# Expert outputs: added into x's rows in DRAM by indirect DMA, instead of stored and gathered into x at the end

## The chip, the cores and the metric

The kernel runs on one core of a Trainium2 chip. The metric is the time of one execution in microseconds on the device; the time before is the median of three runs. The trace used here is of one profiled execution of the same program.

## The reference

Two layers over 512 tokens of width 1024, float32. Each layer adds a mixer's output to x and then a mixture of experts, and at the end x is normalized once more:

```python
for l in range(DEPTH):                                  # DEPTH = 2
    h = rmsnorm(x, norm1_g[l]);  proj = h @ w_in[l]     # attention, pooling, convolution from proj
    x = x + concat([y_a, y_b, y_c]) @ w_out[l]
    h2 = rmsnorm(x, norm2_g[l])
    x = x + hier_moe(h2, ...)     # 16 experts: gate and up 1024x512, silu, down 512x1024
return rmsnorm(x, final_g)        # each token goes to the 2 best experts of its best group
```

## The kernel before

x lies in SBUF as four tiles of 128 tokens (`x[:, tt, :]`). Weights stream from DRAM through one in-order queue, SP's. A piece is 512 KB. A layer has 24 pieces of `w_in`, 8 of `w_out` and 192 of expert weights (8 of gate and up, 4 of down for each of 16 experts). Pieces go to numbered slots: 0 to 11 are the `raw` buffer, 12 to 23 other parts of SBUF ("side" slots, of which four share one semaphore, so that a reader waits for all four), and 16 "deep" slots that serve once a layer. `load` (L363) waits until the slot's former piece has been used and then issues the DMA. The first 40 expert pieces of a layer follow `FIRST_SLOTS`; after them a ring of 24 slots is used. The last pieces of a layer (down of expert 15) lie in slots 4 to 7, where the pieces 0 to 3 of the next layer's `w_in` go too.

The experts of a layer run in order on TensorE: gate and up of expert e (L797), then down of expert e-1 (L816, for the last two experts L821). An expert holds up to 96 tokens. Its rows of h2 are gathered from DRAM by indirect DMAs on POOL's queue (L578), transposed on VectorE (L1687), and its gated output is copied out of PSUM by ScalarE (`y_rows`, L1164) into `ysb`. For experts 0 to 13 (`STORED`) POOL then stores `ysb` to `y_rows` in DRAM (`store`, L586: four DMAs of 96 KB, rows of 1 KB). The store of expert e-4 stands in POOL's program between the gathers of expert e. Experts 14 and 15 don't go through DRAM: their outputs are placed by products into PSUM (`last_sums`, L841 and L842), and VectorE adds those to x (`add_sum`, L1459).

When all stores have landed, POOL issues eight indirect DMAs, two for each tile of x (its tokens' first and second expert). Six gather with an add into x (L611, `compute_op=ALU.add`), two (`LATE`) gather plainly into other buffers, from which VectorE adds them (`add_late`, L1446). Then come the four `add_sum`, the squares on ScalarE (L1109), and the norm. In layer 0 the next layer's first four pieces of `w_in` are split into a high half by ScalarE (`hi`, L396) and a low half by VectorE (`lo`, L401). Before, all four `lo` stand ahead of the `add_sum`. On SP's queue piece 4 of the next layer's `w_in` waits until the last tile's gathers have landed (L467).

```python
for j in range(4):
    norm_lo(2 * l, (2 * j, 2 * j + 1))      # low half of the normed x, VectorE, L1483
```

Of the kernel before, what the change touches and what calls it, by code (L numbers as in the profile page):

```python
# [23 lines left out]
P = 128  # L24
# [36 lines left out]
FIRST_SLOTS = (*range(RAW + 6), *range(RING_E, FIRST), *range(RAW + 6, RING_E))  # L61
# [8 lines left out]
ZERO_ROW = STORED * CAP  # L70
# [4 lines left out]
LATE = 2  # L75
# [30 lines left out]
C_N = C_QUAD + 1  # L106
# [23 lines left out]
def trunk(nc, t, out):  # L130
    with ExitStack() as ctx:
# [31 lines left out]
        tab_over = sb("tab_over", [P, EXTRA], I32)  # L163
        tabf = sb("tabf", [P, 2 * E])
        warm = sb("warm", [P, 2 + 2 * DEPTH])
        yidx = sb("yidx", [P, 2, TOPE, TT], I32)
# [13 lines left out]
        h2d = [nc.dram_tensor(f"h2_rows{l}", (SEQ, D), F32, kind="Internal").ap() for l in range(DEPTH)]  # L180
        h2q = [rows.rearrange("t (q n) -> (t q) n", q=4) for rows in h2d]
# [30 lines left out]
        late_rows = [ar(A_L, D), ar(A_V, D)]  # L212
# [87 lines left out]
        yc_in = [sem(f"yc_in{tt}") for tt in range(TT)]  # L300
        ysum_ready, late_add = sem("ysum_ready"), sem("late_add")
# [219 lines left out]
        def _(pool):  # L521
# [30 lines left out]
            for l in range(DEPTH):  # L552
# [28 lines left out]
                def store(e):  # L581

                    pool.wait_ge(y_set, STORED * l + e + 1)
                    rows = yd[e * CAP:(e + 1) * CAP, :].rearrange("(s i) (c n) -> c i s n", s=SG, c=4)
                    for c in range(4):
                        pool.dma_start(rows[c], ysb[G * c:G * c + G, :].rearrange("i (s n) -> i s n", s=SG)).then_inc(y_stored, 16)  # L586

                for e in range(E):
# [3 lines left out]
                    gather(e, (SG - 1,))  # L592
                store(STORED - 2)
# [5 lines left out]
                if l == 0:  # L599
                    pool.wait_ge(y_zero, 16 * (1 + EXTRA))  # L600
                pool.wait_ge(y_stored, 64 * STORED * (l + 1))
                for tt, k in ((2, 0), (3, 0), (0, 0), (0, 1), (1, 0), (2, 1), (3, 1), (1, 1)):
                    at = bass.IndirectOffsetOnAxis(ap=yidx[:, 0, k, tt:tt + 1], axis=0)
                    if k and tt < LATE:
                        if tt:
                            pool.wait_ge(w_used, (l + 1) * PIECES_L - 8)
                        pool.indirect_dma_start(late_rows[tt], None, yd, at).then_inc(yc_in[tt], 16)
                        continue
                    if k:
                        pool.wait_ge(yc_in[tt], 32 * l + 16)  # L610
                    pool.indirect_dma_start(x[:, tt, :], None, yd, at, compute_op=ALU.add).then_inc(yc_in[tt], 16)  # L611
# [3 lines left out]
                with pool.If(extra > 0):  # L615
                    pool.wait_ge(late_add, LATE * (l + 1))
# [10 lines left out]
                    for k in range(TOPE):  # L627
                        if k:
                            pool.wait_ge(over[l].xg_in, 16 * (EXTRA + TT))
                        for tt in range(TT):  # L630
                            pool.indirect_dma_start(x[:, tt, :], None, yd, bass.IndirectOffsetOnAxis(ap=yidx[:, 1, k, tt:tt + 1], axis=0),
# [467 lines left out]
        def _(sc):  # L1099
# [268 lines left out]
        def _(ve):  # L1368
# [74 lines left out]
            def add_late(l, tt):  # L1443

                ve.wait_ge(yc_in[tt], 32 * (l + 1))
# [548 lines left out]
```

## Time and profile before

| | |
|---|---|
| median of three runs | 1169.62 us (1167.87 to 1170.56) |
| the profiled execution: its own time | 1169.02 us |
| its span, first to last instruction | 1167.2 us |
| TensorE busy | 1099.8 us, 94% of the span |
| VectorE, ScalarE, GpSimd busy | 533.6, 298.9, 207.4 us |
| DMA, mean over the span | 244 GB/s |
| granted clock of TensorE, mean | 0.975 |

Times in the trace count from the span's start. Layer 0's experts run from about 300 to 562 us, layer 1's from about 879 to 1142 us. TensorE is the engine that works nearly all the time. What a saving elsewhere is worth depends on where TensorE waits for it, so the stretches between the experts and the following norm, and the DMA's load beneath the experts, are read one by one.

### The profile page before, as it was taken

What the parts mean: (1) busy time and instruction counts of PE and PEld (TensorE: products, weight loads), DVE (VectorE), ACT (ScalarE), POOL (GpSimd) and SP (SyncE); (2) the same over time, 40 slices, a digit from 0 to 9 for tenths busy, and PEclk for the clock granted to TensorE, in tenths of its full rate; (3) what the DMA queues carried; (4) which work ended last, traced back from release to release, by engine and by line L of the source; (5) the groups of instructions that cost most, each with busy time, mean ns of one, the idle gap of its engine ahead of it and who ended that gap; (6) DMA issues with size and microseconds to landing.
All of it is one profiled execution on the core that took longest, in us unless ns stands there. A gap on an engine that the chain in (4) does not pass through costs nothing. (4 is left out here: it accounts for less than half of the span.)

```text
span 1167.2 us, 27605 instructions
## 1 busy us (share of the span) xinstructions
PE 1099.8 (94%) x12160; PEld 865.8 (74%) x12160; DVE 533.6 (46%) x1237; ACT 298.9 (26%) x572; POOL 207.4 (18%) x277
## 2 busy tenths in 40 slices
PE   8999998999899999999589999989998999999994
PEld 7866885688687978786378668847886899788952
DVE  5997997435211201110369889964352112111114
ACT  5234238522000010000242341484320000100002
POOL 4200000000332333322200000000012333233231
PEclk9999999999999999999889999999989999999997
DMA  9832211127979999999924122011299799999996
GB/s 344 266 123 86 73 36 55 49 97 296 400 267 368 403 402 403 401 406 366 296 106 126 55 87 83 30 38 55 90 345 400 267 399 403 403 402 403 405 333 173
DMA packets 87655, 284.27 MB, mean 244 GB/s; under 512 B 11888, under 2 KB 11952, under 8 KB 87520
## 3 DMA queue, kind: packets, MB, share of 16 engines
q1 hardware_dynamic: 71040, 237.60, 53.6%
q0 software_dynamic: 16480, 44.75, 12.0%
q8 instruction: 99, 1.62, 0.6%
q14 instruction: 36, 0.29, 0.1%
HBM read 259.23 MB, written 23.07 MB: 242 GB/s over the span
## 5 line engine op out<-in xcount | busy, mean ns | idle before, releaser
L1694 DVE SCALAR_TENSOR_TENSOR arena<-ps,gslot,arena 128x128 f32<-128x128 f32 x96 | 27.8, 344 | 409.2 <-ACT arena L1157 409.2
L797 PE MATMUL ps<-raw,arena 128*32 128x256 f32 x2880 | 166.8, 385 | 9.6 <-DVE arena L1687 8.8
L797 PEld LDWEIGHTS ps<-raw,arena 128*32 128x32 f32 x2880 | 133.0, 111 | 38.7 <-DVE arena L1687 9.1
L797 PE MATMUL ps<-arena 128*32 128x256 f32 x2784 | 160.6, 379 | 0.6 <-issue 0.3
L797 PEld LDWEIGHTS ps<-arena 128*32 128x32 f32 x2784 | 129.2, 110 | 27.2 <-issue 6.0
L578 POOL DMA_INDIRECT gain<-h_rows,tab x96 | 93.9, 978 | 278.4 <-DVE arena L1687 226.1
L420 PE MATMUL ps<-a_hi,w_hi 128*128 128x512 f32 (+1 forms) x304 | 121.4, 399 | 2.8 <-DVE w_lo L401 2.1
L422 PE MATMUL ps<-a_hi,w_lo 128*128 128x512 f32 (+1 forms) x304 | 118.7, 390 | 0.0
L421 PE MATMUL ps<-a_lo,w_hi 128*128 128x512 f32 (+1 forms) x304 | 118.7, 390 | 0.0
L1157 ACT ACTIVATE arena<-ps 128x384 f32<-128x384 f32 x32 | 15.7, 491 | 346.9 <-PE ps L797 346.9
L396 ACT ACTIVATE w_hi<-raw 128x1024 fp32r<-128x1024 f32 (+1 forms) x64 | 65.3, 1023 | 141.9 <-PE ps L422 130.6
L1510 DVE SCALAR_TENSOR_TENSOR arena<-arena,chan 128x512 f32<-128x512 f32 x120 | 90.0, 750 | 3.3
L401 DVE TENSOR_TENSOR w_lo<-raw,w_hi 128x1024 fp32r<-128x1024 f32 (+1 forms) x64 | 74.8, 1172 | 34.9 <-ACT w_hi L396 34.5
L586 POOL DMA_DIRECT2D y_rows<-arena x112 | 63.4, 582 | 100.8 <-ACT arena L1164 100.7
L420 PEld LDWEIGHTS ps<-a_hi,w_hi 128*128 128x128 f32 (+1 forms) x304 | 56.3, 185 | 30.2 <-issue 15.8
L420 PE MATMUL ps<-w_hi,a_hi 128*128 128x512 f32 x192 | 75.1, 391 | 0.0
L527 POOL DMA_DIRECT2D gain<-in_norm_g x2 | 1.1, 554 | 415.3 <-PE ps L959 415.3
L422 PE MATMUL ps<-w_hi,a_lo 128*128 128x512 f32 x192 | 74.7, 389 | 0.0
L421 PE MATMUL ps<-w_lo,a_hi 128*128 128x512 f32 x192 | 74.7, 389 | 0.0
L816 PE MATMUL ps<-arena,pw 128*32 128x256 f32 x1152 | 68.2, 386 | 3.4 <-DMA arena<-in_w_dn 3.4
L642 PE MATMUL ps<-cst 128*128 128x128 f32 x392 | 54.9, 301 | 15.1 <-DVE x_sb L1459 15.1
L816 PE MATMUL ps<-raw,arena 128*32 128x256 f32 x1152 | 67.3, 379 | 0.0
(235 smaller groups left out, 1506.5 us busy)
## 6 DMA issues: line engine op xcount, KB each, us to landing
raw<-in_w_gu SPq DMA_DIRECT2D x120, 512.0 KB
arena<-in_w_gu SPq DMA_DIRECT2D x116, 512.0 KB
raw<-in_w_dn SPq DMA_DIRECT2D x64, 512.0 KB
arena<-in_w_dn SPq DMA_DIRECT2D x52, 512.0 KB
raw<-in_w_in SPq DMA_DIRECT2D x40, 512.0 KB
y_rows<-arena POOLq DMA_DIRECT2D x112, 96.0 KB
deep<-in_w_gu SPq DMA_DIRECT2D x20, 512.0 KB, 12.9
raw<-in_w_out SPq DMA_DIRECT2D x16, 512.0 KB
```

The costliest lines, as they stand in the source:

```text
L396: nc.scalar.activation(split_slot(w_hi, k, w), at_slot(slot_of[n], w), ACT.Copy).then_inc(w_hi_set, 1)
L401: nc.vector.tensor_tensor(split_slot(w_lo, k, w), at_slot(slot_of[n], w), split_slot(w_hi, k, w).bitcast(F32), ALU.subtract).then_inc(w_lo ...
L420: nc.tensor.matmul(o, lh, rh, start=start, stop=False)
L421: nc.tensor.matmul(o, lh, rl, start=False, stop=False)
L422: return nc.tensor.matmul(o, ll, rh, start=False, stop=stop)
L578: pool.indirect_dma_start(xg[:, s * QC:(s + 1) * QC], None, h2q[l], bass.IndirectOffsetOnAxis(ap=tab[:, s, e:e + 1], axis=0)).then_inc(xg_ ...
L586: pool.dma_start(rows[c], ysb[G * c:G * c + G, :].rearrange("i (s n) -> i s n", s=SG)).then_inc(y_stored, 16)
L642: T.matmul(ps[:, bank, 3 * P:4 * P], left, right, start=True, stop=True)
L797: mm = T.matmul(o, rows, piece[:, :, c * P:(c + 1) * P], start=b == 0, stop=b == 7)
L816: mm = T.matmul(ps[G * c:G * c + G, D_BANK + s, 0:QC], act, piece[:, c // 2, c % 2 * QC:(c % 2 + 1) * QC], start=b == 0, stop=b == 3)
L1510: V.scalar_tensor_tensor(out=acc[:, m, :], in0=src, scalar=w, in1=acc[:, m, :], op0=ALU.mult, op1=ALU.add).then_inc(conv_tap, 1)
L1694: ins = V.scalar_tensor_tensor(out=slu[:, s, :], in0=hidden(e, 1)[:, s, :], scalar=gslot[:, s, e:e + 1], in1=slu[:, s, :], op0=ALU.mult, o ...
```

## The change

`store` no longer writes expert rows to `y_rows`. It adds them by three indirect DMAs (128 rows of 1 KB each) with an add straight into a copy of x in DRAM, `xd[l]`, at rows given by `tab_out`. That table is `tab`, with empty places sent to spare rows behind x; VectorE makes it in `spare_rows`, three instructions. POOL writes x to `xd[l]` with four plain DMAs of 512 KB right behind the three gathers of expert 0, and after the last add it reads x back with four plain DMAs. `add_late`, the late buffers and the index table of the first choice are gone. Each add waits for the adds of the expert before.

The next layer's `w_in` pieces go to slots moved by four: 0 to 3 into slots 8 to 11, last used by gate and up of expert 14, 4 to 7 into 0 to 3, 8 to 11 into 4 to 7. `FIRST_SLOTS` is turned likewise. SP's wait for the gathers is removed. Of the four `lo`, one stays ahead of the `add_sum`; three move behind the first three pairs of `norm_lo`.

```diff
-FIRST_SLOTS = (*range(RAW + 6), *range(RING_E, FIRST), *range(RAW + 6, RING_E))
+FIRST_SLOTS = (*range(4, RAW), *range(4), *range(RAW, RAW + 6), *range(RING_E, FIRST), *range(RAW + 6, RING_E))
-LATE = 2
+LO_AHEAD = 1
+        xd = [nc.dram_tensor(f"x_rows{l}", (SEQ + CAP, D), F32, kind="Internal").ap() for l in range(DEPTH)]
+        xq = [rows.rearrange("t (q n) -> (t q) n", q=4) for rows in xd]
@@ slots
-                slot = k % RAW
+                slot = (k + 4) % RAW
@@ SP
-                        if l and g == 1 and j == 0:
-                            sp.wait_ge(yc_in[TT - 1], 32 * l)
@@ POOL
+                    for rows in xd:
+                        pool.dma_start(rows[SEQ:SEQ + CAP, :], zeros[0:CAP]).then_inc(y_zero, 16)
...
                 def store(e):
+                    if e == 0:
+                        pool.wait_ge(tab_out_set, l + 1)
+                        for tt in range(TT):
+                            pool.wait_ge(x_moved[tt], 32 * l + 16)
+                        if l == 0:
+                            pool.wait_ge(y_zero, 16 * (1 + EXTRA + DEPTH))
                     pool.wait_ge(y_set, STORED * l + e + 1)
-                    rows = yd[e * CAP:(e + 1) * CAP, :].rearrange("(s i) (c n) -> c i s n", s=SG, c=4)
-                    for c in range(4):
-                        pool.dma_start(rows[c], ysb[G * c:G * c + G, :].rearrange("i (s n) -> i s n", s=SG)).then_inc(y_stored, 16)
+                    if l or e:
+                        pool.wait_ge(y_stored, 16 * SG * (STORED * l + e))
+                    for s in range(SG):
+                        pool.indirect_dma_start(xq[l], bass.IndirectOffsetOnAxis(ap=tab_out[:, s, e:e + 1], axis=0),
+                                                ysb[:, s * QC:(s + 1) * QC], None, compute_op=ALU.add).then_inc(y_stored, 16)
...
                     gather(e, (SG - 1,))
+                    if e == 0:
+                        for tt in range(TT):
+                            pool.dma_start(xd[l][tt * P:(tt + 1) * P, :], x[:, tt, :]).then_inc(x_moved[tt], 16)
...
-                for tt, k in ((2, 0), (3, 0), (0, 0), (0, 1), (1, 0), (2, 1), (3, 1), (1, 1)):
-                    (eight indirect gathers, six with an add into x)
+                pool.wait_ge(y_stored, 16 * SG * STORED * (l + 1))
+                for tt in range(TT):
+                    pool.dma_start(x[:, tt, :], xd[l][tt * P:(tt + 1) * P, :]).then_inc(x_moved[tt], 16)
@@ ScalarE, y_rows(l, e)
-                    sc.wait_ge(y_stored, 64 * (STORED * l + e))
+                    sc.wait_ge(y_stored, 16 * SG * (STORED * l + e))
@@ VectorE
             def sum_ready(l, tt):
-                if tt < LATE:
-                    ve.wait_ge(late_add, LATE * l + tt + 1)
-                else:
-                    ve.wait_ge(yc_in[tt], 32 * (l + 1))
+                ve.wait_ge(x_moved[tt], 32 * (l + 1))
                 ve.wait_ge(ysum_ready, TT * l + tt + 1)
+            def spare_rows(l):
+                link(V.tensor_tensor(spare[:], cst[:, C_SPARE:C_SPARE + SG].unsqueeze(2).to_broadcast([P, SG, E]), tab[:], ALU.subtract))
+                link(V.scalar_tensor_tensor(out=spare[:], in0=gslot[:], scalar=0.0, in1=spare[:], op0=ALU.is_equal, op1=ALU.mult))
+                V.tensor_tensor(tab_out[:], spare[:], tab[:], ALU.add).then_inc(tab_out_set, 1)
@@ extras: five small instructions that made yidx[:, 0] are removed
@@ the norm's low halves
                     norm_lo(2 * l, (2 * j, 2 * j + 1))
                     if l == 0:
                         lo(ve, n0 + j)
+                    elif j + LO_AHEAD < AHEAD:
+                        lo(ve, n0 + j + LO_AHEAD)
@@ end of a layer
-                    for tt in range(LATE):
-                        add_late(l, tt)
@@ next_lo
-                        for j in range(AHEAD):
+                        for j in range(LO_AHEAD):
```

## Rows read from the trace of the kernel before

**Rows 1.** Timeline, layer 0's end, VectorE, ScalarE, TensorE: start, us, instruction, idle before.

```profile
577.75 1.23 DVE L1446 TENSOR_TENSOR x_sb<-arena,x_sb 128x1024 f32<-128x1024 f32 x1 [12.17 <-DMA arena<-y_rows,yidx]
578.90 4.62 DVE L401 TENSOR_TENSOR w_lo<-raw,w_hi 128x1024 fp32r<-128x1024 f32 x4
...
594.54 5.36 DVE L1483 SCALAR_TENSOR_TENSOR a_lo<-ps,gcol,a_hi 128x512 fp32r<-128x512 f32 x8 [2.18 <-ACT a_hi L1149]
...
566.83 1.06 ACT L396 ACTIVATE w_hi<-raw 128x1024 fp32r<-128x1024 f32 x1 [3.39 <-DMA raw<-in_w_in]
...
579.05 1.28 ACT L1104 ACT_TABLE_LOAD   x1
...
584.69 1.06 ACT L1109 ACTIVATE arena<-x_sb 128x1024 f32<-128x1024 f32 x1 [4.14 <-DVE x_sb L1459]
...
584.71 3.78 PE L642 MATMUL ps<-cst 128*128 128x128 f32 x16 [15.11 <-DVE x_sb L1459]
```

**Rows 2.** Timeline, layer 1's end, VectorE, TensorE and POOL.

```profile
1152.03 1.22 DVE L1446 TENSOR_TENSOR x_sb<-arena,x_sb 128x1024 f32<-128x1024 f32 x1 [4.67 <-DMA arena<-y_rows,yidx]
1153.17 2.48 DVE L1459 TENSOR_TENSOR x_sb<-ps,x_sb 128x1024 f32<-128x1024 f32 x2
...
1145.69 0.50 PE L841 MATMUL ps<-a_hi 96*128 96x512 f32 x1 [0.18 <-DVE a_lo L1707]
...
1119.65 2.20 POOL L586 DMA_DIRECT2D y_rows<-arena  x4 [16.66 <-ACT arena L1164]
...
1138.81 1.55 POOL L611 DMA_INDIRECT x_sb<-y_rows,yidx  x1 [0.30 <-issue]
```

**Rows 3.** Timeline of SP's queue at layer 0's end: weight pieces issued.

```profile
528.82 10.14 SPq L371 DMA_DIRECT2D raw<-in_w_dn  x8
557.20 60.77 SPq L371 DMA_DIRECT2D raw<-in_w_in  x18
```

**Rows 4.** Timeline, TensorE waiting for down pieces of expert 13, both layers.

```profile
532.66 5.39 PE L816 MATMUL ps<-arena,pw 128*32 128x256 f32 x96 [1.38 <-DMA arena<-in_w_dn]
...
1111.43 7.07 PE L816 MATMUL ps<-arena,pw 128*32 128x256 f32 x96 [1.98 <-DMA arena<-in_w_dn]
```

**Rows 5.** Windows: length, then PE, PEld, DVE, ACT, POOL, clock, DMA share, GB/s.

```profile
331.00:363.00 32.00, 32.00 (x591) 25.32 (x593) 4.85 (x14) 3.02 (x5) 10.47 (x14) 1.00 0.71 250
600.00:620.00 20.00, 20.00 (x90) 16.54 (x89) 11.74 (x16) 5.33 (x6) 0.00 (x0) 1.00 0.15 42
908.00:940.00 32.00, 32.00 (x596) 27.68 (x587) 4.85 (x14) 2.58 (x4) 10.79 (x15) 1.00 0.77 278
1083.00:1099.00 16.00, 16.00 (x297) 15.68 (x294) 2.43 (x7) 1.29 (x2) 3.29 (x5) 1.00 1.03 406
1112.00:1114.00 2.00, 2.00 (x28) 1.32 (x22) 0.00 (x0) 0.00 (x0) 0.00 (x0) 0.52 1.05 419
```

**Rows 6.** DMA queues in 970 to 1000 us: packets, MB, share of 16 engines.

```profile
q1 hardware_dynamic: 3160, 10.43, 88.1%
q0 software_dynamic: 672, 1.57, 13.8%
```

**Rows 7.** DMA queues in 1127 to 1153 us, the eight gathers of layer 1.

```profile
q0 software_dynamic: 1152, 4.19, 76.2%
```

**Rows 8.** DMA queues in 563 to 569 us, gathers of layer 0 beside weights.

```profile
q0 software_dynamic: 213, 0.80, 68.1%
q1 hardware_dynamic: 213, 0.79, 36.0%
```

**Rows 9.** Timeline of POOL: stores of experts 0 and 12, layer 1.

```profile
910.27 2.30 POOL L586 DMA_DIRECT2D y_rows<-arena  x4 [1.96 <-ACT arena L1164]
...
1100.21 2.21 POOL L586 DMA_DIRECT2D y_rows<-arena  x4 [11.88 <-ACT arena L1164]
```

**Rows 10.** Timeline of VectorE, layer 1's start: rows of expert 1, then expert 0's product.

```profile
886.45 0.45 DVE L1687 STREAM_TRANSPOSE arena<-gain 128x256 f32<-128x256 f32 x1 [2.12 <-DMA gain<-h_rows,tab]
...
892.48 0.87 DVE L1694 SCALAR_TENSOR_TENSOR arena<-ps,gslot,arena 128x128 f32<-128x128 f32 x3 [4.92 <-ACT arena L1157]
```

More of the change, by code:

```diff
@@ L69 @@
 STORED = E - LAST
-ZERO_ROW = STORED * CAP
+ZERO_ROW = 0
 SUM_BANK = (2, 4, 6, 0)
@@ L105 @@
 C_QUAD = C_SEL + 20
-C_N = C_QUAD + 1
+C_SPARE = C_QUAD + 1
+C_N = C_SPARE + SG
 RW_COLS = 64
@@ L163, in trunk @@
         tab_over = sb("tab_over", [P, EXTRA], I32)
+        tab_out = sb("tab_out", [P, SG, E], I32)
+        spare = sb("spare", [P, SG, E])
         tabf = sb("tabf", [P, 2 * E])
         warm = sb("warm", [P, 2 + 2 * DEPTH])
-        yidx = sb("yidx", [P, 2, TOPE, TT], I32)
+        yidx = sb("yidx", [P, TOPE, TT], I32)
         e2k = sb("e2k", [P, TOPE, TT])
@@ L299, in trunk @@
             sem(n) for n in ("lasthot_set", "put_ready", "put_set", "ylast_hi", "ylast_lo"))
-        yc_in = [sem(f"yc_in{tt}") for tt in range(TT)]
-        ysum_ready, late_add = sem("ysum_ready"), sem("late_add")
+        x_moved = [sem(f"x_moved{tt}") for tt in range(TT)]
+        ysum_ready, tab_out_set = sem("ysum_ready"), sem("tab_out_set")
         x_moe, out_done = sem("x_moe"), sem("out_done")
@@ L597, in _ @@
                 store(STORED - 1)
-                if l == 0:
-                    pool.wait_ge(y_zero, 16 * (1 + EXTRA))
-                pool.wait_ge(y_stored, 64 * STORED * (l + 1))
-                for tt, k in ((2, 0), (3, 0), (0, 0), (0, 1), (1, 0), (2, 1), (3, 1), (1, 1)):
[L603 to L611, printed above, removed]
+                pool.wait_ge(y_stored, 16 * SG * STORED * (l + 1))
+                for tt in range(TT):
+                    pool.dma_start(x[:, tt, :], xd[l][tt * P:(tt + 1) * P, :]).then_inc(x_moved[tt], 16)
                 pool.wait_ge(ovx_set, l + 1)
@@ L615, in _ @@
                 with pool.If(extra > 0):
-                    pool.wait_ge(late_add, LATE * (l + 1))
                     pool.wait_ge(over[l].tab_step, TABLES)
@@ L630, in _ @@
                         for tt in range(TT):
-                            pool.indirect_dma_start(x[:, tt, :], None, yd, bass.IndirectOffsetOnAxis(ap=yidx[:, 1, k, tt:tt + 1], axis=0),
+                            pool.indirect_dma_start(x[:, tt, :], None, yd, bass.IndirectOffsetOnAxis(ap=yidx[:, k, tt:tt + 1], axis=0),
                                                     compute_op=ALU.add).then_inc(over[l].xg_in, 16)
@@ L1441, in add_mixed @@
                 ve.wait_ge(x_mixed, 8 * l + 2 * (tt + 1))
-            def add_late(l, tt):
-                ve.wait_ge(yc_in[tt], 32 * (l + 1))
-                V.tensor_tensor(x[:, tt, :], late_rows[tt], x[:, tt, :], ALU.add).then_inc(late_add, 1)
             def sum_ready(l, tt):
-                if tt < LATE:
-                    ve.wait_ge(late_add, LATE * l + tt + 1)
-                else:
-                    ve.wait_ge(yc_in[tt], 32 * (l + 1))
+                ve.wait_ge(x_moved[tt], 32 * (l + 1))
                 ve.wait_ge(ysum_ready, TT * l + tt + 1)
@@ L1621, in extras @@
                     link(V.scalar_tensor_tensor(out=R["ex"], in0=R["count"], scalar=float(q), in1=R["ex"], op0=ALU.is_gt, op1=ALU.add))
-                V.scalar_tensor_tensor(out=R["b2"], in0=e2k[:], scalar=float(CAP), in1=p2k[:], op0=ALU.mult, op1=ALU.add)
-                V.tensor_scalar(R["c2"], e2k[:], float(STORED), None, ALU.is_lt)
                 link(V.tensor_tensor_scan(R["cum"], cst[:, C_ONE:C_ONE + E], R["ex"], 0.0, ALU.mult, ALU.add))
-                link(V.scalar_tensor_tensor(out=R["c2"], in0=p2k[:], scalar=float(CAP), in1=R["c2"], op0=ALU.is_lt, op1=ALU.mult))
                 V.tensor_tensor(first_of[:], R["cum"], R["ex"], ALU.subtract)
                 V.tensor_copy(ovx[:, EXTRA:EXTRA + 1], R["cum"][:, E - 1:E])
-                link(V.scalar_tensor_tensor(out=R["c2"], in0=R["b2"], scalar=float(-ZERO_ROW), in1=R["c2"], op0=ALU.add, op1=ALU.mult))
-                V.tensor_scalar(yidx[:, 0], R["c2"], float(ZERO_ROW), None, ALU.add)
                 link(V.tensor_tensor(R["cmp"], R["cum"].unsqueeze(1).to_broadcast([P, EXTRA, E]),
@@ L1664, in over_rows @@
                 step(V.scalar_tensor_tensor(out=R["d2"], in0=R["b2"], scalar=float(OVER_ROW - ZERO_ROW - E * P), in1=R["d2"], op0=ALU.add, op1=ALU.mult))
-                V.tensor_scalar(yidx[:, 1], R["d2"], float(ZERO_ROW), None, ALU.add)
+                V.tensor_scalar(yidx[:], R["d2"], float(ZERO_ROW), None, ALU.add)
                 for k in range(TOPE):
@@ L1776, in _ @@
                 if l == 0:
-                    ve.wait_ge(y_zero, 16 * (1 + EXTRA))
+                    ve.wait_ge(y_zero, 16 * (1 + EXTRA + DEPTH))
                 for v, (h, b) in enumerate(DOTS):
@@ L1891, in _ @@
                 rows_t(l, 1)
+                spare_rows(l)
                 last_choice()
@@ L1935, in _ @@
                     last_y(l, 1)
-                    for tt in range(LATE):
-                        add_late(l, tt)
                     next_lo()
@@ L1955, in shape_constants @@
     c[:, C_QUAD] = np.arange(P) // G
+    c[:, C_SPARE:C_SPARE + SG] = 4 * (SEQ + G * np.arange(SG) + np.arange(P)[:, None] % G) + np.arange(P)[:, None] // G
     c[:, C_TOK:C_TOK + TT] = np.arange(SEQ).reshape(TT, P).T
```

1 line of the change is left out of this document (removed).

## The prediction

> **What bounds the kernel now.** I read the chain that ended last first: apart from the mixer it is TensorE's expert products, then two stretches that no product fills, one behind each layer's experts. The timelines of these two show what ends last there. Behind layer 0, TensorE is idle for 15.11 us until VectorE's `add_sum` gives x; VectorE itself waited 12.17 us for the second late gather, which landed at 577.75, and then did four low halves (4.62 us) before its first `add_sum` could begin [rows 1]. Behind layer 1 the late gather landed at 1152.03 and the first `add_sum` began at 1153.17, while TensorE had begun its last sums at 1145.69 [rows 2]. So the gathers set both ends: a change that makes x ready earlier wins there, down to what is late next.
>
> Then the windows, for the DMA beneath the experts. There is a hole early in each layer's experts (a share of 0.71 at 331 to 363 and of 0.77 at 908 to 940), and full load (1.03, 406 GB/s) towards the end [rows 5]. The reader is to see that this load already stops TensorE: it waited 1.38 us in layer 0 and 1.98 us in layer 1 for the down pieces of expert 13 [rows 4]. So from the hole to that landing the DMA engines have no slack at all, and every microsecond of engine time added between them comes out at the experts' end. The expert stage is bound by TensorE and DMA together.
>
> **What goes, behind layer 0.** The landing of the gathers no longer counts. Late next is ScalarE. It was free for `hi` at 566.83 - 3.39 = 563.44 and waited for the next layer's first piece [rows 1], which SP issued only at 557.20 though it had been free since 528.82 + 10.14 = 538.96 [rows 3]. In the new slots these four pieces can be issued from 538.96 on, 24 us before ScalarE wants them. ScalarE then does four `hi` (1.03 each, 4.1), the table load (1.28) and a small activation (0.2), and is at the first square at 569.1, against 584.69 [rows 1]. VectorE needs one `lo` (1.15) after 564.3, so its first `add_sum` runs at 565.8, ahead of ScalarE. Gain: 584.69 - 569.1 = 15.5 us.
>
> The three moved `lo` (3 x 1.15) stand between pairs of `norm_lo` (2 x 0.67 = 1.34 [rows 1]). A step of VectorE there becomes 2.5 us. TensorE's twelve projection products of a step take 12 x 20 / 90 = 2.7 us at the pace of 600 to 620 [rows 5]. They are hidden, by 0.2 us a step; were that cover gone, they would cost up to 3.5 us.
>
> **Behind layer 1.** Sums of tile 0 are in PSUM four products after 1145.69, at 1147.0. The first `add_sum` can start there, against 1153.17 [rows 2]. The remaining three follow as before (tile 3's sums were in at 1150.5; its turn would come at 1152.4). Gain: 6.1 us. In both places x must be back by then. In layer 1: copy at 1119.4, three adds issued at 1.55 + 0.3 us each to 1125 [rows 2], landing some 6.4 us on, as the last stores did in the chain, 1131; four reads of 2.1 MB in 5.3 us at 400 GB/s and some 3 us of issue and landing, 1140. Slack 7 us. In layer 0 the reads share the engines with `w_in` pieces 4 to 11, and equal bytes went through both queues in such a mix [rows 8], so 2.1 MB take 10.5 us: 552 to 563, ahead of 565.8. Slack 3 us.
>
> **What is added beneath the experts.** Each layer writes x once more, 2.1 MB, 5.3 us of DMA, behind expert 0's gathers. Against full load at 1.03 the holes of [rows 5] have (1.03 - 0.71) x 32 = 10 us free in layer 0 and (1.03 - 0.77) x 32 = 8 us in layer 1: hidden, and 5.3 us a layer if not. Gathers of expert 1 queue behind it. Their last transpose was at 886.45; 3 to 4 us later is 890, ahead of 892, and VectorE idles 4.92 us there [rows 10]. A loss at this place would also be swallowed, since the landing of expert 13's pieces comes later anyway. Pieces 40 to 43 now wait for expert 1's use instead of expert 0's, some 11 us; they are needed 40 us later, and the backlog with x's write in it keeps the engines busy until then. `spare_rows` (three instructions near 0.3 us) lies in the 4.92 us; the five removed instructions lay ahead of a DMA wait: both nothing. Two zero writes of 0.4 MB near 50 us have 18 us until their reader. POOL spends 5.2 instead of 2.2 us on a store; the gather queued behind it is 3 us later and has over 15 us until gate and up need it.
>
> The price is the add itself. Plain rows of 1 KB take 13.8% x 30 / 1.57 = 2.64 us of engine time per MB [rows 6]. The eight gathers of layer 1 took 76.2% x 26 = 19.8 us for 4.19 MB [rows 7]; the two plain ones are 1.05 MB, 2.8 us, so the six with an add took 17.0 us for 3.15 MB, 5.4 per MB. The same sum over layer 0's gathers (queue shares from 549 to 580) gives 5.1. An add costs 2.45 to 2.77 us per MB more. It is real loss, not waiting: beside weights, 1.59 MB passed in 6 us, 265 GB/s, at full shares [rows 8]. A store is 4 x 96 KB = 0.393 MB, so an expert costs 0.96 to 1.09 us more; I take 1.02.
>
> The adds that count are those between the hole and the landing of expert 13's pieces. Stores come every 15.8 us (910.27 for expert 0, 1100.21 for expert 12) [rows 9]; 0 and 1 fall into the hole, 13 comes after: 11 a layer. 11 x 1.02 = 11.2 us, twice 22.4.
>
> A longer stall also costs clock. After the 1.98 us wait the granted clock stood at 0.52, the lower of its two levels of 1.2 and 2.4 GHz [rows 5], and expert 13's down took 7.07 us; after the 1.38 us wait it took 5.39 [rows 4]. Layer 0, with its longer wait, will look like layer 1: 1.7 us.
>
> Sum: 22.4 + 1.7 - 15.5 - 6.1 = +2.5 us. The profiled execution has 1169.02 (its span 1167.2 and 1.8 around it), giving 1171.5; the median of the runs lies 0.6 above it, giving 1172.1.
>
> The bounds: the add's destination is now DRAM and its rows 1 KB; no row shows that. Below, it could cost no more than a store: 0, and the sum is -21.6 (no longer stall then, so no clock term). Above, the extra could be a fixed time for each row: (5.4 - 2.52) us x 16 / 244 rows of 4 KB in a MB is 0.19 us of one engine for a row (2.52 is the weights' 88.1% x 30 / 10.43 [rows 6]), and 384 rows on 16 engines make 4.5 us an expert, 99 for both layers, +79. Against the upper end speaks that 1 KB rows already travel together: the 14 DMAs of [rows 6] have 672 packets, of which 14 x 16 carry no data, so 448 for 1.57 MB, 3.5 KB each.
>
> Two rules of the Trainium skill pull apart here. "DMA: Bandwidth & Descriptors" (SDMA does more than copy) lists the add as a unit inline with the data stream, and its fit of a transfer's time by bytes has no term for it; by this alone the sum would be -21.6. "Collectives: The Full Stack" (The bandwidth ceiling) says that a reduce reads two sources over one ring and so runs at half the rate; that is 2.64 us per MB extra, and +2.9 in place of +2.5. The trace's 5.1 to 5.4 against 2.64 agrees with the second.
>
> **Rivals.**
>
> *The add is cheap.* With both reads overlapped, or SBUF as the source the quicker one, c us an expert instead of 1.02 gives 22c - 21.6: 1148 at 0, 1159 at 0.5, 1166 at 0.8. For it: the price was read on gathers into SBUF. Against it: [rows 8].
>
> *The add is dear.* A fixed part per row, or reading the destination in DRAM, stalls an engine. Above 1.3 us an expert it decides: 1178 at 1.3, 1194 at 2, 1249 at 4.5. TensorE would then wait in most experts from the middle of a layer on.
>
> *x comes back late.* If the last adds need 16 us to land (the longest of the gathers), the readback in layer 0 ends near 573 instead of 563 and costs 7 us, in layer 1 3 us: 1182.
>
> *The hole doesn't hold x's write.* 5.3 us a layer at most, 1183; counted with the one before.
>
> **How the numbers follow.** A measurement of this kernel can't tell less than about 0.2%, 2.3 us, from no change. My case (the add at about double, 0.8 to 1.3 us an expert, 1167 to 1178) has 0.47: of it 0.03 faster, 0.21 same, 0.23 slower. The cheap add 0.31, all but 0.01 faster. The dear add 0.14 and the late readback with the hole 0.08, both slower. Together: faster 0.33, same 0.22, slower 0.45. The range 1152 to 1190 leaves out the lowest end of the cheap add and the upper part of the dear one, some 0.15. Mine alone is 1167 to 1178.
>
> **What would show it.** In the profile after: first square of layer 1's first norm some 0 us after TensorE's last sum instead of 15 (first gain); first `add_sum` at the end 1.4 us after the last sums begin; the software queue's time per MB near twice 2.64 in the stores' part; weights per 30 us down from 10.4 to about 9.8 MB; TensorE waiting for weights some 11 us a layer, first in the later half. The prediction is wrong if the software queue's time per MB stays near 2.6 or goes far beyond 5.4, or if `add_sum` waits for `x_moved`.

## The result, and the profile after

The change makes the kernel slower: a median of 1178.87 us over three runs (1177.07 to 1179.82) against 1169.62, a ratio of 1.0079 with a 95% interval of 1.0052 to 1.0106. The forecast was 1172.1 with a range of 1152 to 1190. The profiled execution after took 1177.07 us, its span is 1175.3. The two spans differ by 8.1 us, and the account below is made between them. The medians differ by 9.3: the execution that was profiled is the fastest of the three.

I cut each trace at the same four places and subtracted. "Expert stretch" runs from the first gate and up product of a layer to the end of its last sum. The places in brackets are those in the kernel after.

| | before | after | difference |
|---|---|---|---|
| expert stretch, layer 0 | 269.61 | 284.56 (299.90 to 584.46) | +14.9 |
| last sum to layer 1's first projection product | 26.49 | 10.85 (to 595.31) | -15.6 |
| layer 1's mixer, norms and router | | | -1.0 |
| expert stretch, layer 1 | 271.21 | 287.02 (877.71 to 1164.73) | +15.8 |
| last sum to the end of the span | 16.54 | 10.57 | -6.0 |
| sum | | | +8.1 |

Both gains behind the experts came out as forecast. The loss beneath them, forecast as 12.9 (the adds and a slower clock) and 11.2, is 14.9 and 15.8. First the gains: the timeline of the kernel after at layer 0's end (VectorE, ScalarE, GpSimd, TensorE) and at layer 1's end; it answers to [rows 1, 2].

```profile
580.93 2.48 DVE L1455 TENSOR_TENSOR x_sb<-ps,x_sb 128x1024 f32<-128x1024 f32 x2 [0.43 <-PE ps L846]
...
578.19 3.90 ACT L400 ACTIVATE w_hi<-raw 128x1024 fp32r<-128x1024 f32 x4
582.10 1.28 ACT L1108 ACT_TABLE_LOAD   x1
583.40 0.20 ACT L1108 ACTIVATE warm<-warm 128x1 f32<-128x1 f32 x1
583.51 1.04 ACT L1113 ACTIVATE arena<-x_sb 128x1024 f32<-128x1024 f32 x1
...
567.24 2.24 POOL L616 DMA_DIRECT2D x_sb<-x_rows  x4 [7.50 <-DMA x_rows<-arena,tab_out]
...
586.48 3.68 PE L646 MATMUL ps<-cst 128*128 128x128 f32 x16 [2.02 <-DVE x_sb L1455]
...
1161.21 2.48 DVE L1455 TENSOR_TENSOR x_sb<-ps,x_sb 128x1024 f32<-128x1024 f32 x2 [1.80 <-PE ps L846]
```

The releaser at the head of `add_sum` has changed. It was VectorE's own queue behind a DMA; now it is TensorE's last sums (L846) in both layers, and no wait for `x_moved` shows. TensorE's wait of 15.11 us for x is now 2.02. ScalarE is what sets the first square: four `hi`, the table load and the small activation stand end to end up to 583.51.

Now the loss. These are TensorE's long waits for weights in the timeline of the kernel after; they answer to [rows 4].

```profile
509.44 8.06 PE L820 MATMUL ps<-arena,pw 128*32 128x256 f32 x96 [5.02 <-DMA arena<-in_w_dn]
546.10 6.82 PE L820 MATMUL ps<-arena,pw 128*32 128x256 f32 x96 [2.69 <-DMA arena<-in_w_dn]
...
1087.75 7.07 PE L820 MATMUL ps<-arena,pw 128*32 128x256 f32 x96 [4.28 <-DMA arena<-in_w_dn]
1126.39 6.80 PE L820 MATMUL ps<-arena,pw 128*32 128x256 f32 x96 [5.67 <-DMA arena<-in_w_dn]
```

With the shorter ones, waits for weights add up to 9.92 us in layer 0 (1.38 before) and 12.48 in layer 1 (1.98 before). Behind a wait the same 96 products take 6.8 to 8.1 us where they took 5.39 before at expert 13 in layer 0 (5.4 to 5.8 us at experts without a stall). Against 5.39 that is 4.1 us in layer 0 (2.67 + 1.43) and 3.1 in layer 1 (1.68 before). Windows of the kernel after show the clock and the DMA's load (the last numbers are clock, DMA share, GB/s):

```profile
331.00:363.00 32.00, 32.00 (x584) 28.58 (x583) 5.09 (x14) 2.58 (x4) 15.37 (x12) 1.00 0.92 308
...
509.00:513.00 4.00, 3.56 (x36) 1.98 (x40) 0.00 (x0) 0.00 (x0) 0.31 (x1) 0.50 1.03 406
513.00:517.00 4.00, 4.00 (x64) 2.28 (x60) 0.00 (x0) 0.00 (x0) 0.00 (x0) 0.76 1.02 400
```

The clock is at 0.50, the lower of its two levels, in the 4 us behind the wait of 5.02 us. The first row is the hole of layer 0: its share rose from 0.71 to 0.92. That alone doesn't say that x's write filled it: the run without that write, below, has a share of 0.91 in the same place (334 to 366 us of its trace). By the trace's packet records x's rows moved at 296 to 310 us, at full shares; what they can have pushed into the hole is weights.

Next, what held the weights up. The DMA queues in 970 to 1000 us of the kernel after, to set against [rows 6] (packets, MB, share of the 16 engines):

```profile
q1 hardware_dynamic: 2790, 10.05, 85.1%
q0 software_dynamic: 959, 1.31, 19.4%
```

The software queue moved less (1.31 MB against 1.57) and took more of the engines. The profile's page counts packets by size. Its line of all packets, before:

```profile
DMA packets 87655, 284.27 MB, mean 244 GB/s; under 512 B 11888, under 2 KB 11952, under 8 KB 87520
```

And after:

```profile
DMA packets 94599, 285.05 MB, mean 243 GB/s; under 512 B 11472, under 2 KB 22288, under 8 KB 94464
```

Between 512 B and 2 KB there were 64 packets; there are 10816 now, and the 28 stored experts (14 a layer) with 384 rows of 1 KB each make 10752. Each added row travels in a packet of its own.

To price one set, the three adds of an expert, I took the stretch 370 to 530 us, where the engines are full. The software queue there in the kernel before:

```profile
q0 software_dynamic: 3323, 7.70, 12.6%
```

After:

```profile
q0 software_dynamic: 5553, 7.45, 21.0%
```

With the adds of four experts a layer left (an experiment below, as are the next three):

```profile
q0 software_dynamic: 1487, 3.72, 6.7%
```

With the adds doubled:

```profile
q0 software_dynamic: 8299, 9.91, 30.4%
```

Added without an index:

```profile
q0 software_dynamic: 5654, 7.38, 20.8%
```

Scattered without an add:

```profile
q0 software_dynamic: 2592, 7.08, 11.4%
```

The third has almost nothing but the experts' gathers: 6.7% x 160 = 10.7 us for 3.72 MB. Taken off the others, it leaves the stores:

| | engine time | MB | us per MB |
|---|---|---|---|
| plain stores (before) | 9.4 | 3.98 | 2.4 |
| scattered with add (after) | 22.9 | 3.73 | 6.1 |
| the same, doubled | 37.9 | 6.19 | 6.1 |
| added without index | 22.6 | 3.66 | 6.2 |
| scattered without add | 7.5 | 3.36 | 2.2 |

An add costs 6.1 - 2.4 = 3.7 us per MB more, or 1.46 us for an expert's 0.393 MB, and eleven of them 16 us a layer. The subtraction takes the same gathers from every run, though their experts follow each other at different paces. The packet records of the same stretch in the kernel after need no subtraction: 3766 packets of 1024 bytes took 23.8 us of the sixteen engines for 3.86 MB, 6.2 per MB, 101 ns a packet; the plain packets of 4096 bytes in this queue took 168 ns (166 before), 2.5 to 2.6 per MB. So the add's price is 3.6 to 3.7 either way, and a plain scatter (2.5 by its packets) is not cheaper than a plain store.

### The profile page after: what moved, and what is told of

It is laid out like the page before. It is cut to its first block and busy times, and to the rows that moved or that the text cites. A ratio compares the mean times of both kernels' runs of the same rounds, so it can differ in the third digit from the quotient of the medians.

```text
span 1175.3 us, 27600 instructions
## 1 busy us (share of the span) xinstructions
PE 1106.6 (94%) x12160; PEld 843.4 (72%) x12160; DVE 532.3 (45%) x1229; ACT 298.3 (25%) x572; POOL 263.4 (22%) x251
## 5 line engine op out<-in xcount | busy, mean ns | idle before, releaser
L801 PE MATMUL ps<-raw,arena 128*32 128x256 f32 x2880 | 169.0, 387 | 11.6 <-issue 6.6
L801 PEld LDWEIGHTS ps<-raw,arena 128*32 128x32 f32 x2880 | 125.8, 112 | 50.4 <-issue 16.1
L597 POOL DMA_INDIRECT x_rows<-arena,tab_out x84 | 132.2, 1573 | 128.3 <-ACT arena L1168 111.2
L801 PEld LDWEIGHTS ps<-arena 128*32 128x32 f32 x2784 | 121.9, 110 | 39.4 <-issue 9.3
L820 PE MATMUL ps<-arena,pw 128*32 128x256 f32 x1152 | 73.3, 409 | 18.1 <-DMA arena<-in_w_dn 18.1
L820 PEld LDWEIGHTS ps<-arena,pw 128*32 128x32 f32 x1152 | 49.1, 118 | 40.6 <-issue 24.3
L424 PEld LDWEIGHTS ps<-a_hi,w_hi 128*128 128x128 f32 (+1 forms) x304 | 56.3, 185 | 30.1 <-issue 15.8
```

Of the source, the lines that this page charges most:

```text
L424: nc.tensor.matmul(o, lh, rh, start=start, stop=False)
L597: pool.indirect_dma_start(xq[l], bass.IndirectOffsetOnAxis(ap=tab_out[:, s, e:e + 1], axis=0), ysb[:, s * QC:(s + 1) * QC], None, compute_ ...
L801: mm = T.matmul(o, rows, piece[:, :, c * P:(c + 1) * P], start=b == 0, stop=b == 7)
L820: mm = T.matmul(ps[G * c:G * c + G, D_BANK + s, 0:QC], act, piece[:, c // 2, c % 2 * QC:(c % 2 + 1) * QC], start=b == 0, stop=b == 3)
```

## The experiments

### Without the add

```diff
-    ysb[:, s * QC:(s + 1) * QC], None, compute_op=ALU.add).then_inc(y_stored, 16)
+    ysb[:, s * QC:(s + 1) * QC], None).then_inc(y_stored, 16)
```

> The changed kernel with the scatters of expert rows as plain writes, without the add (left out: the sum in x's rows; a row keeps the last value written). Same 84 DMAs, same 1 KB rows, same table. In the changed kernel the software queue takes 23.2% of 16 engines for 1.57 MB in 410 to 440 us where before took 13.8%: 1.41 us more for each expert's rows. Theory: it is the add (a second read for each row) that costs this. Then the share falls back to about 14%, both experts' stretches shorten by about 15 us each, and the kernel takes 1178.9 - 22 x 1.41 = about 1148. Rival: it is the shape, one packet for each 1 KB row instead of one for about four: then the share stays near 23% and the time at 1179. In between the two share the cost.

1208.37 us, ratio 1.0317 (1.0279 to 1.0354), slower than any theory had it. The DMA side did what the theory of the add says: the packets under 2 KB are back at 11536, 2.2 us per MB (2.5 by its packets), and TensorE waits for no weights at all. Yet the stretches are 302.3 and 300.9 us. Windows of this run around one scatter (issued 427.26 to 430.8) show a new thing:

```profile
426.00:430.00 4.00, 4.00 (x69) 2.99 (x69) 0.00 (x0) 0.80 (x1) 2.13 (x3) 1.00 1.00 359
430.00:433.00 3.00, 2.06 (x10) 0.32 (x8) 0.00 (x0) 0.00 (x0) 1.79 (x2) 1.00 0.92 309
433.00:437.00 4.00, 3.82 (x72) 3.08 (x76) 0.00 (x0) 0.00 (x0) 0.00 (x0) 1.00 1.04 414
```

For 3 us TensorE starts 10 products (69 in the 4 us ahead), at full clock, with its weights there; its timeline puts the idle time down to "issue", that is, to nothing that the profile shows. It happens in both layers from the end of each set's third scatter on, for some 3 us behind the first twelve sets of a layer and 2 behind the last two. The add's share of the cost is therefore not read from this run's time, only from its queue rows. The cause of the crawl stays open.

### Without x's write beneath the experts

Zeros are put into x's copies early, and x isn't written behind expert 0's gathers. So x itself is missing from what is read back.

```diff
-                    if e == 0:
-                        for tt in range(TT):
-                            pool.dma_start(xd[l][tt * P:(tt + 1) * P, :], x[:, tt, :]).then_inc(x_moved[tt], 16)
```

> The changed kernel without the write of x to DRAM beneath the experts (left out: x itself in the rows read back; they start from zeros written near 50 us instead, 8 more DMAs of 512 KB there). Theory, as predicted: the write lies in the hole of the DMA's load and costs nothing that comes out at the end: 1177 to 1179. Rival: the 2.1 MB a layer push all later weights back, 5.3 us a layer: 1168, with the experts' stretches 5 us shorter each.

1173.80 us, ratio 1.0034 (1.0021 to 1.0048). The expert stretches are 284.49 and 285.43: as after in layer 0, 1.6 us shorter in layer 1, with waits for weights of 10.22 and 11.01. The profiled span, 1175.4, is that of the kernel after. But that execution is the slowest of the run's ten, and 2.9 us of its span lie ahead of layer 0's experts (its first product there is at 302.78, after's at 299.90). The write costs 0 to 1.6 us a layer by the traces and some 5 us in all by the medians (the two intervals don't overlap), where 10.6 would be its engine time. Half hidden is what the medians say; which of the two is nearer stays open. The time lies below my first figure and above the rival's.

### The old slots

```diff
-FIRST_SLOTS = (*range(4, RAW), *range(4), *range(RAW, RAW + 6), *range(RING_E, FIRST), *range(RAW + 6, RING_E))
+FIRST_SLOTS = (*range(RAW + 6), *range(RING_E, FIRST), *range(RAW + 6, RING_E))
-                slot = (k + 4) % RAW
+                slot = k % RAW
```

> The changed kernel with the slots of before (first slots and w_in's), SP's wait still gone. Theory: the next layer's first pieces can only be issued when expert 15's down has used slots 4 to 7, some 6 to 8 us before the sums end; ScalarE waits for them beside the readback of x, and the first square comes 1 to 5 us later: 1180 to 1184. Experts' stretches unchanged. Rival: turning the first slots, which lets pieces 40 to 43 wait for expert 1's use, costs lead beneath the experts; then these stretches shorten by some us each and the kernel is not slower, or faster, than 1178.9.

1181.73 us, ratio 1.0098 (1.0073 to 1.0123), within the expectation. Last sum to first projection product is 11.6 us instead of 10.85: ScalarE waited 0.81 us for the fourth piece. The stretches are 285.46 and 288.45, about 1 us longer each. The two intervals overlap, so what the slots are worth is under what was measured here.

### The slots and the moved low halves on the kernel before

The kernel before with both, and with SP's wait for the gathers (L467) taken out, as in the change.

```diff
-                        if l and g == 1 and j == 0:
-                            sp.wait_ge(yc_in[TT - 1], 32 * l)
...
+LO_AHEAD = 1
...
+                    elif j + LO_AHEAD < AHEAD:
+                        lo(ve, n0 + j + LO_AHEAD)
```

> The kernel before with only the other parts of the change: the moved slots, SP's wait for the gathers removed, and three low halves moved into the norm. Stores and gathers as before. Theory: these parts cost nothing and give what is theirs behind layer 0: the weights no longer share the engines with the late gathers until 577.75 (in layer 1, without weights, the last gather lands 11.3 us after its issue instead of 16.3), some 5 us, and three low halves less ahead of the sums, 3.4 us: 1161. The experts' stretches stay as before, within 1 us, which puts all of the loss on the scatters. Rival: the slots cost beneath the experts, then 1165 to 1170.

1170.34 us, ratio 1.0014 (0.9997 to 1.0030): no gain. Its stretches, 270.84 and 270.52, are those of before (1.2 more, 0.7 less), so nothing of the loss comes from the slots. VectorE's timeline tells where the gain went:

```profile
583.04 1.22 DVE L1445 TENSOR_TENSOR x_sb<-arena,x_sb 128x1024 f32<-128x1024 f32 x1 [12.35 <-DMA arena<-y_rows,yidx]
584.18 1.22 DVE L402 TENSOR_TENSOR w_lo<-raw,w_hi 128x1024 fp32r<-128x1024 f32 x1
```

The gather landed at 583.04 instead of 577.75, since, as I read it, more pieces of `w_in` now ran beside it. That used up the gain of the three low halves. So I put SP's wait back, and changed nothing else:

> The kernel before with the new slots and with three of the low halves moved into the norm, as in the run before of this kind, but with SP's wait for the first gathers kept ahead of the second group of w_in pieces. Theory: that run gained nothing because pieces 4 to 11 ran beside the gathers and made the last one land at 583.0 instead of 577.8. With the wait kept the last gather lands at 573 to 578, one low half follows it instead of four (3.5 us less), and the first square is at 577 to 581 instead of 584.7: 1161 to 1166. Rival: the gathers are slow by their own packets, whatever runs beside them, and the moved low halves are made up by something else: 1169 to 1171.

1164.24 us, ratio 0.9969 (0.9951 to 0.9987), as expected. The same row of VectorE:

```profile
575.92 1.23 DVE L1447 TENSOR_TENSOR x_sb<-arena,x_sb 128x1024 f32<-128x1024 f32 x1 [7.71 <-DMA arena<-y_rows,yidx]
```

A wait that looks like a brake in SP's queue was worth 7 us to the last gather, and 5 to 6 to the kernel.

### Fewer adds: the slope downwards

```diff
+KEPT = (0, 1, 12, 13)
...
+                    if e not in KEPT:
+                        return
                     for s in range(SG):
                         pool.indirect_dma_start(xq[l], ...
```

> The kernel after, with the adds of experts 2 to 11 left out (their rows never reach x, so that part of the output is missing); experts 0, 1, 12 and 13 still add. Everything else, x's write, the readback, the slots, is kept. Theory: the whole loss beneath the experts is DMA engine time of the adds. Then only one add (expert 12's) lies in the full part, the stretch from the first gate product to the last sums goes back to about 270 us in both layers (284.6 and 287.0 after), the waits for weights to about 2 us, and the time is 1177 - 29 = 1148. Rival: something else of the change (x's write in the hole, the order of the pieces, GpSimd's time) makes a good part of it: stretches of 278 or more and 1162 or more.

1143.27 us, ratio 0.9796 (0.9766 to 0.9825), 5 below the theory's figure. Both stretches are 268.51, TensorE waits for no weights, and the transitions are the short ones. So x's write, the readback, the slots and the moved low halves cost nothing that shows where the adds are out: without these adds there is no loss. It doesn't follow that x's write is free beside fourteen adds, where the engines have no slack; the run without it says up to 5 us. The stretches are 1.1 and 2.7 us shorter than before, which had ten plain stores there too.

### Doubled adds: the slope upwards

```diff
+                    for s in range(SG):
+                        pool.indirect_dma_start(xq[1 - l], (the same rows, with the add) ...
```

> The kernel after, with each expert's three adds issued a second time, into the other layer's copy of x (so layer 1's readings of it are wrong). Theory of engine time: 1.41 us an expert is what the add takes of the sixteen engines beyond plain stores, but a second set takes all of its own time, 0.232 x 30 / 2 = 3.5 us by the share of 410 to 440 us. Eleven to thirteen such sets a layer make 38 to 45 us, 1177 + 80 = 1257 (1250 to 1270), and TensorE waits for weights in most experts from the middle of a layer. Rival: the engines are shared well and the price is mainly a row's latency on one queue, which a second set hides: 1200 or less.

1237.44 us, ratio 1.0583 (1.0553 to 1.0612), between the theory and its rival. The stretches grew by 26.6 us (311.19) and 25.1 (312.12). The theory was right and its number wrong: the 3.5 us that I took for a set included the gathers' share of the queue. By the table above a set takes 6.1 x 0.393 = 2.4 us, and eleven take 26. A set's engine time is the same doubled. Another 6.2 us came behind layer 0, where last sum to first projection product is 17.01 us: VectorE now waited for the readback (3.73, 2.26 and 0.58 us ahead of three of its adds), which is the prediction's "x comes back late" at a heavier load. (The second copy is overwritten or not read, so the wrong readings that the expectation speaks of don't arise.)

### The add without the scatter

Each expert's rows are added by four direct transfers into consecutive rows of x's copy, so that they reach wrong tokens.

```diff
-                    for s in range(SG):
-                        pool.indirect_dma_start(xq[l], ..., compute_op=ALU.add).then_inc(y_stored, 16)
+                    rows = xd[l][e % 5 * CAP:(e % 5 + 1) * CAP, :].rearrange("(s i) (c n) -> c i s n", s=SG, c=4)
+                    for c in range(4):
+                        pool.dma_start(rows[c], ysb[G * c:G * c + G, :].rearrange("i (s n) -> i s n", s=SG), accum_op=ALU.add).then_inc(y_stored, 16)
```

> The kernel after, with each expert's rows added by four direct transfers into consecutive rows of x's copy (in the form of the kernel before's stores, with the add), and not scattered by index: the rows land at wrong places. It parts the add from the scatter. Theory: the price belongs to the add, which sends each 1 KB row by itself: small packets stay near 22000, the software queue's share in 410 to 440 us stays near 23%, stretches 284 to 287 and 1174 to 1180. Rival: the index breaks rows apart (each row a packet because each has its own address) and the add alone is cheap: share 14 to 16%, stretches near 272, 1150 to 1155.

The time, 1699.22 us (ratio 1.4537, 1.4506 to 1.4569), says nothing of the add: with other values in x, layer 1's router overfilled an expert, and the kernel went through its long branch for the overflow (TensorE's products rise from 12160 to 13016, and SP loads weights again). The expert stretches end ahead of that branch, and they are 284.93 and 288.01, those of the kernel after to within 1 us; the price is 6.2 us per MB. The index costs nothing that shows; the add costs all. Its page has 10816 packets between 512 B and 2 KB, as after. Together with the first experiment: it is the add that sends each row in a packet of its own.

### The low halves back ahead of the norm

```diff
-LO_AHEAD = 1
+LO_AHEAD = 4
```

> The kernel after with the three low halves back ahead of the norm (four in one go, as before the change). Theory: they lie beside TensorE's sums and ScalarE's table load there, VectorE is free for them only behind its last adds, so the first square is late by at most 3.5 us and, since VectorE was idle while ScalarE made its high halves, by about 1: 1178 to 1181. Rival: all 3.5 us count, 1182; or the low halves inside the norm had cost TensorE its cover there, and this run is faster than after by 1 to 2: 1176.

1179.40 us, ratio 1.0089 (1.0071 to 1.0107), as the first theory had it and not to be told from after. In its trace the first `add_sum` begins at 583.36 instead of 580.93, and last sum to first projection product is 12.03 instead of 10.85 us. By this one trace moving them was worth 1.2 us beside scattered adds.

### A version that beats both

If adds are dear in the DMA, the kernel before pays for six of them too. First all eight gathers plain, VectorE adding (six adds placed ahead of the last rows), on top of the slots, the moved low halves and SP's wait:

```diff
-LATE = 2
+LO_AHEAD = 1
+LATE = 2 * 4
...
-                for tt, k in ((2, 0), (3, 0), (0, 0), (0, 1), (1, 0), (2, 1), (3, 1), (1, 1)):
+                for i in range(LATE):
...
-                    pool.indirect_dma_start(x[:, tt, :], None, yd, at, compute_op=ALU.add).then_inc(yc_in[tt], 16)
+                    pool.indirect_dma_start(late_rows[i], None, yd, at).then_inc(yc_in[tt], 16)
```

> The kernel before with the new slots, the moved low halves, SP's wait kept, and eight plain gathers into eight places of SBUF in place of two plain and six adding ones; VectorE does all eight adds (six of them ahead of the last two experts' rows), each 1.22 us. Theory: since the adds of a gather cost 5.1 to 5.4 us of engine time per MB against 2.64 of plain ones, 3.15 MB of gathers lose 2.6 x 3.15 = 8 us, and no gather waits for another. Then x is ready some 8 us earlier at both ends than in the kernel before, beside the 3.5 us of the low halves behind layer 0: 1169 - 8 - 3.5 - 6 = 1151 (1148 to 1156). Rival: the last gathers wait for the place of SBUF (free only when the experts' last weights are used), so what is won is little: 1162 to 1166.

1161.25 us, ratio 0.9940 (0.9921 to 0.9959). The gathers became as quick as hoped. In 1127 to 1147 us of this run, against [rows 7]:

```profile
q0 software_dynamic: 1101, 3.99, 53.0%
```

That is 10.6 us for 3.99 MB, 2.66 per MB, against 19.8 for 4.19 with six adding. The time of 1151 that was expected didn't come, nor was it the rival's wait for a free place. But VectorE's adds now stand ahead of the last `a_lo`, and TensorE waits for it. VectorE, then TensorE, in layer 0, whose stretch is now 280.78 us where the last run has 270.33:

```profile
567.26 5.02 DVE L1447 TENSOR_TENSOR x_sb<-arena,x_sb 128x1024 f32<-128x1024 f32 x4 [2.51 <-DMA arena<-y_rows,yidx]
575.19 1.28 DVE L1705 TENSOR_TENSOR a_lo<-ps,a_hi 96x512 fp32r<-96x512 f32 x2 [2.91 <-issue]
...
575.93 0.80 PE L839 MATMUL ps<-a_hi 96*128 96x512 f32 x1 [7.97 <-DVE a_lo L1705]
```

Then four plain and four adding, all four adds of VectorE behind its last product:

```diff
-LATE = 2
+LO_AHEAD = 1
+LATE = 4
...
-                for tt, k in ((2, 0), (3, 0), (0, 0), (0, 1), (1, 0), (2, 1), (3, 1), (1, 1)):
+                for tt, k in ((2, 0), (3, 0), (0, 0), (1, 0), (0, 1), (3, 1), (1, 1), (2, 1)):
```

> The kernel before with the new slots, the moved low halves, SP's wait kept, and four of the eight gathers plain (the second choice of every token tile) and four adding, none of which waits for another; VectorE does four adds of 1.22 us behind its work for the last two experts' rows. Theory, from the runs with two and with eight plain gathers: two adding gathers fewer save 1.05 MB x 2.6 = 2.7 us of engine time and the two waits of 2.0 and 2.4 us in GpSimd's queue, so the last gather lands some 5 to 7 us sooner (575.9 and 1144.9 with two plain); VectorE then ends its four adds 4.9 us behind its last product of 1138.7, at 1143.6, where the first add of the sums began at 1146.0; behind layer 0 at 572 to 574 where it was 578.2. 1160.1 - 4.7 - 2.4 = 1153 as a profile, 1153 to 1157 as a median, about 0.987 of before. Rival: VectorE is stopped by the order of the gathers (tile 0's second lands late, and all others wait behind it), and little is won: 1160 to 1164.

1161.42 us, ratio 0.9935 (0.9909 to 0.9960): the rival's figure. VectorE's timeline of this run:

```profile
570.62 1.22 DVE L1447 TENSOR_TENSOR x_sb<-arena,x_sb 128x1024 f32<-128x1024 f32 x1 [6.17 <-DMA arena<-y_rows,yidx]
573.25 3.62 DVE L1447 TENSOR_TENSOR x_sb<-arena,x_sb 128x1024 f32<-128x1024 f32 x3 [1.41 <-DMA arena<-y_rows,yidx]
576.79 1.22 DVE L402 TENSOR_TENSOR w_lo<-raw,w_hi 128x1024 fp32r<-128x1024 f32 x1
```

The last gather came 2.7 us sooner than with two plain ones (573.25 against 575.92), and two more adds of 1.2 us stand behind it. Both versions are some 7 us faster than before and 17 than after. The version with two plain gathers has some 4 of these 7 already (1164.24), and its interval touches theirs, so what the further plain gathers add is some 3 us at most and not clear of noise.

## Why the prediction was right, and where its sum was off

The time lies in the stated range of 1152 to 1190, and both the direction and the places of gain and loss are the forecast ones. The sum is not: +2.5 us was forecast, the medians differ by 9.3, and 1178.87 lies just above the range of the forecast's own case, 1167 to 1178. The range held because it was wide on that side.

**The bound.** The claim "From the hole to that landing the DMA engines have no slack at all" held: with the adds of ten experts out, the stretches lost 16 and 18.5 us; with a second set they gained 26.6 and 25.1.

**Behind layer 0.** Forecast gain 15.5. The first square stands 0.95 us ahead of the end of the last sum, where it stood 15.09 behind: 16.0. The later steps kept 15.6 of it at the first projection product. The pieces were there and ScalarE was what came next, as forecast.

**Behind layer 1.** Forecast 6.1, measured 6.0. The first `add_sum` begins some 1.4 to 1.7 us after expert 15's sums can start (`a_lo` issued at 1158.12 ends by 1159.4; `add_sum` at 1161.21).

**The moved low halves** are hidden: VectorE alternates between two `norm_lo` and one `lo` from 593.76 to 602.5, and TensorE's products beside it show no wait.

**The hole and x's write.** That the write is hidden is not shown in full: the stretches' traces say 0 and 1.6 us, the medians 5 in all, and the hole's share is the same with the write and without. The last rows of expert 1 were transposed from 890.71 on, for 890 forecast, but layer 1's experts began 1.7 us sooner than before: counted from there the rows are 6.0 us later, not 3 to 4. TensorE's wait for them was 0.33 us. The first down product nevertheless stands 26.5 us behind the start of the stretch where it stood 23.7 before, 2.9 us later; the granted clock was 0.50 there from 877 to 883 us, against 0.72 before from 879 to 885. As the forecast said of a loss at this place, a later landing covers it.

**The adds, and the step that failed.** The mechanism was right, the term "an expert costs 0.96 to 1.09 us more; I take 1.02" too small: it measures 1.46. Two things were in it. The price was read on gathers with rows of 4 KB, 5.1 to 5.4 us per MB, and 1 KB rows cost 6.1. And the reason given against more, "that 1 KB rows already travel together", was read from plain stores and doesn't hold for adds: an added row goes alone. By the table 3.7 us per MB more make 1.46 us for 384 rows. Had each row cost the 0.19 us of the upper bound, it would be 4.5 us, so most of the extra goes with the bytes. (By the packets, an added row of 1 KB takes 101 ns of an engine, a plain one a quarter of 166, so 60 ns more, where that bound has 190.) How much of the step from 5.1 or 5.4 to 6.1 is the smaller row and how much the destination, DRAM instead of SBUF, no run parted. Eleven times 1.46 is 16.1 a layer, for 14.9 and 15.8 measured; these two include what x's write and the clock cost. The place was forecast too: TensorE's waits came in the later half of a layer, most of them for down pieces (18.1 of 22.4 us), and its weights per 30 us fell to 10.05 MB in layer 1 and to 9.49 in 410 to 440 us.

**The clock.** Forecast 1.7 us in layer 0, behind the landing of expert 13's down pieces, and it came: these 96 products took 6.82 us there (5.39 before), 1.43 more, and 6.80 in layer 1 (7.07 before), 0.27 less. The landing itself is the adds' term. Counted from the start of the stretch, expert 13's down products begin at 246.20 us instead of 232.67 in layer 0 and at 248.68 instead of 231.98 in layer 1, 13.5 and 16.7 us later. With the clock's part that makes 15.0 in layer 0, for 14.9 measured at the stretch's end, and 16.4 in layer 1, for 15.8. The other long stall of each layer also has slow products behind it (8.06 and 7.07 us, at 0.50 and 0.57 of the clock), but they lie ahead of that landing and are covered by it.

**The sum.** Forecast 24.1 - 21.6 = +2.5; measured 30.7 - 21.6 - 1.0 = +8.1. Against the forecast's 22.4 for the adds stand the two late landings, 30.2; the add's price (22 x 1.46 = 32) accounts for it, with the part of x's write, between nothing and some 5 us, not parted from it. By the price, 1.46, what came is the rival "The add is dear" at its lower end ("Above 1.3 us an expert it decides"), which had a chance of 0.14. Its sign, TensorE waiting in most experts from the middle of a layer on, came in part: five waits in layer 0 and four in layer 1. Of the rivals, the cheap add fell with its own sign: the software queue's time per MB did not stay near 2.6.

**The two rules.** The runs here have 3.7 us per MB extra, 2.5 times a plain store. The Trainium skill's "Collectives: The Full Stack" (The bandwidth ceiling), two sources at half the rate, gave twice, the right side and too little. The Trainium skill's "DMA: Bandwidth & Descriptors" lists the add inline (SDMA does more than copy), and its fit (Anatomy of one DMA) has no term for it; that would have given 1148, and the measured 1178.87 speaks against that use of it.

## What to carry to other kernels

An add in a DMA isn't free where the DMA engines are full: price it from the queue's share over megabytes, at the row size it will have, and count only the sets that lie between the last slack and the next late landing. Moving adds from the end of a stage, where few things wait for them, into its middle, where the engines are full, removed 22 us of waiting here and cost 31; with the adds of experts 0, 1, 12 and 13 alone, no loss showed. And when a gain shows at one place, try which part of the change makes it: here the cheap part (slots, low halves, a wait kept, more plain gathers) was worth 7 us without the dear one, somewhat more than half of it by the first three.

## What the runs showed of the hardware that was not expected

- Transfers with an add send each 1 KB row as a packet of its own, with an index or without (10816 packets of 512 B to 2 KB, 64 before), and take 6.1 us of the sixteen engines' time per MB, against 2.2 to 2.5 for plain rows of 1 KB, scattered or not.
- A plain indexed scatter from SBUF to DRAM lets TensorE start only some 10 products in 3 us at full clock, behind each set, and the stretches are 301 and 302 us where they are 268.5 without most of the sets. The same scatter with an add doesn't, nor does a plain direct store. The profile names no releaser; the cause wasn't found.
- With one wait less in the queue of the weights the last indexed gather landed 7 us later (583.04 against 575.92), with more weight loads beside it.
